# 120 products that nobody reads, appended behind the last transposes of a decoder block

## The chip, the cores and the metric

The kernel runs on one core of a Trainium2 chip. The metric is the device time of one execution in microseconds (us), lower being better. The kernel before took 1650.3 us, the median of three runs (1649.29 to 1653.98).

## What is computed

The reference is one layer of a hybrid decoder block over 512 tokens, 16 meta tokens and a model width of 1024, in float32. Two attention mixers come first; nearly all of the time goes to the second half, a feed-forward part with 16384 single-neuron experts picked by product keys:

```python
q = (xc @ w_q).reshape(PEER_CHUNK, PEER_HEADS, 2, PEER_DQ // 2)
sc = jnp.einsum('chpd,hpkd->chpk', q, sub_keys)
...                                   # the 16 best of 128*128 experts per head and their softmax g
u_sel = u[expert]
v_sel = v[expert]
a = jax.nn.gelu(jnp.einsum('cd,chkd->chk', xc, u_sel), approximate=False) * g
return jnp.einsum('chk,chkd->cd', a, v_sel)
...
h = layer_norm(DEEPNORM_ALPHA * h + y, ln2_g[l], ln2_b[l])
```

The output is the normalised residual stream of the 512 tokens.

## The kernel before

Five engines each run their own list of instructions, written out by hand inside one block, with semaphores between them. TensorE takes most of the work. Every float32 operand is split into two parts of type fp32r: `hi`, the rounded value, and `lo`, the rest. `split_product` (L495 to L497) then makes one product of three: high by low, low by high, high by high, all summed in one bank of PSUM. Weights come in slabs of 128 x 1024, four at a time in a ring: SyncE loads them into `raw`, ScalarE writes `hi` (L482), VectorE writes `lo` (L486). A slab gives 8 such triples, so 24 matmuls.

Of the 528 tokens, 368 (`DENSE`) go through all 16384 experts: 128 slabs of the up weights (`banks[s % RING]`, 128x368 products of `hT_hi` and `hT_lo`), GELU, gates, then 128 slabs of the down weights (products of `act_hi` and `act_lo`). The other tokens gather single expert rows by indirect DMA, and VectorE works on them (L1290, L1300).

The end of TensorE's list is this. The last two slabs are taken output bank by output bank (`expert_values(v, m)` for m from 0 to 7), each followed by a small plain float32 product for the meta and gathered part (L1803) that signals `v_mm`. VectorE then adds the bank to the residual in `acc` (L1415, `y_added`). `turn_result(k)` transposes three 128x128 blocks of `acc` (L1786) into the wide PSUM areas `wide[2]`, `wide[3]` and `wide[0]`. The four `wide` areas are pairs of the eight banks, so `wide[1]` is banks 2 and 3, and no transposed block goes there. After the last transpose TensorE signals `out_turned`.

Behind that signal VectorE does the last layer norm by itself for three blocks of 128 tokens: statistics (L1371), moments (L1374), scaling from PSUM into `tok` (L1382), shift (L1392). ScalarE adds a square root (L829) and GpSimd a correction of its reciprocal (L619 to L623). SyncE sends each block of `tok` to the output (L574, L578) and waits until all has landed. The block's end (shown as L270) is a barrier: each engine drains and reports, GpSimd collects the reports and releases all.

Of the kernel before, what the change touches and what calls it, by code (L numbers as in the profile page):

```python
# [21 lines left out]
P = 128  # L22
D = 1024
SEQ = 512
# [37 lines left out]
DENSE = SEQ - P - EXTRA  # L62
# [87 lines left out]
F16 = mybir.dt.float16  # L150
# [116 lines left out]
def build(nc, x, meta, consts, buckets, outside, norm_cols, b_cols, rel_bias, sinks, w_forget, w_proj, w_merge, w_out,  # L267
          w_pq, subkeys, u_exp, v_exp, u_rows, norm_rows, out):
    ctx = ExitStack()
    with ctx:  # L270
# [1165 lines left out]
        def _(pe):  # L1436
# [373 lines left out]
                last = turn_result(k)  # L1810
            last.then_inc(out_turned, 1)


def constants():

    c = np.zeros((P, C_COLS), np.float32)
    c[:, C_ID:C_ID + P] = np.eye(P)
    c[:, C_MASK:C_MASK + P] = np.where(np.arange(P)[None, :] > np.arange(P)[:, None], NEG, 0.0)
    c[:, C_IOTA:C_IOTA + P] = np.arange(P)
    c[:, C_IOTA16:C_IOTA16 + TOPK] = np.arange(TOPK)  # L1820
    c[:, C_EPS] = EPS
    c[:, C_ONE] = 1.0
    c[np.arange(P), C_SUM + np.arange(P) // PARTS] = 1.0

    dist = 2 * P - 1 - np.arange(3 * P)
    inside = (dist >= 0) & (dist < P)
    d = np.clip(dist, 1, P - 1).astype(np.float32)
    exact = BUCKETS // 2
    large = exact + (np.log(d / exact) / np.log(P / exact) * (BUCKETS - exact)).astype(np.int32)
    bucket = np.where(dist < exact, np.clip(dist, 0, P), np.minimum(large, BUCKETS - 1))  # L1830
    hot = ((np.arange(BUCKETS)[:, None] == bucket[None, :]) & inside[None, :]).astype(np.float32)
    outside = np.repeat(np.where(inside, 0.0, NEG)[None, :], HEADS, axis=0).astype(np.float32)
    return c, hot, outside
# [59 lines left out]
```

## Time and profile before

| what | value |
|---|---|
| runs | 1649.29, 1650.3, 1653.98 us |
| span of the profiled execution, first to last instruction | 1647.4 us |
| TensorE busy | 1607.1 us (98%) |
| VectorE busy | 1333.8 us (81%) |
| ScalarE busy | 739.8 us (45%) |
| mean granted TensorE clock | 0.995 of full |

The times of the runs hold some microseconds outside the span: the median stands 2.9 us above the span of the profiled execution, whose own time within the three is not told apart. In the rows below, PE is TensorE's matmuls, PEld its weight loads, DVE is VectorE, ACT ScalarE, POOL GpSimd, SP SyncE; a "q" behind a name means the engine's sequencer. The duration given for a matmul overlaps the next one's, so the pace of a stream is read from start to start or from a count over a window, not from the duration of one.

### The profile page before, as it was taken

The page shows a single profiled execution, that of the slowest core. Times are in us where ns is not written, and L with a number is a line of the kernel's source. Part 1 is how long each engine was busy: PE and PEld are TensorE (multiplying, and loading weights), DVE is VectorE, ACT ScalarE, POOL GpSimd, SP SyncE. Part 2 cuts the span into 40 slices and gives each one's busy share as a digit, 9 for nine tenths or more (in the row PEclk, how much of TensorE's full clock was granted, in tenths as well). Part 3 has the DMA queues.
Part 4 walks back from the last instruction along what each step waited for, and adds up shares of the span by engine and source line. Part 5 has one row for each costly group of instructions (what it writes and reads, how often), then busy time and mean ns, then how long its engine had stood idle before and what let it go on. Part 6 is the DMA issues. An engine that isn't in the chain of part 4 may idle for free. (4 is left out here: it accounts for less than half of the span.)

```text
span 1647.4 us, 26956 instructions
## 1 busy us (share of the span) xinstructions
PE 1607.1 (98%) x9840; PEld 1487.9 (90%) x9840; DVE 1333.8 (81%) x2850; ACT 739.8 (45%) x1298; POOL 455.8 (28%) x319
## 2 busy tenths in 40 slices
PE   6999999999899999999999999999999999999996
PEld 4897766788788999999999999999999999999996
DVE  4534656565688989999999989769999989898998
ACT  5314644442433535767667744343333333333331
POOL 0000000000011051431233233424554554556740
PEclk9999999999999999999999999999999999999998
DMA  4561111123154596998999899999999999999992
GB/s 150 122 200 39 52 52 52 49 85 98 65 160 135 162 381 209 330 352 255 326 334 341 286 368 340 371 409 378 406 405 405 405 405 403 391 404 400 405 405 102
DMA packets 192500, 438.01 MB, mean 266 GB/s; under 512 B 18744, under 2 KB 102912, under 8 KB 191984
## 3 DMA queue, kind: packets, MB, share of 16 engines
q1 hardware_dynamic: 80928, 226.94, 38.3%
q0 software_dynamic: 44080, 161.06, 26.4%
q10 hardware_dynamic: 67360, 48.28, 8.9%
q8 instruction: 79, 1.29, 0.3%
q14 instruction: 53, 0.43, 0.1%
HBM read 380.08 MB, written 56.13 MB: 265 GB/s over the span
## 5 line engine op out<-in xcount | busy, mean ns | idle before, releaser
L495 PE MATMUL psS<-hT_lo,hi 128*128 128x368 f32 (+2 forms) x1448 | 496.9, 343 | 0.7 <-DVE hT_lo L1111 0.7
L496 PE MATMUL psS<-hT_hi,lo 128*128 128x368 f32 (+2 forms) x1448 | 488.1, 337 | 0.0
L497 PE MATMUL psS<-hT_hi,hi 128*128 128x368 f32 (+2 forms) x1448 | 486.1, 336 | 0.0
L486 DVE TENSOR_TENSOR lo<-raw,hi 128x1024 fp32r<-128x1024 f32 x322 | 393.5, 1222 | 113.2 <-ACT hi L482 105.9
L482 ACT ACTIVATE hi<-raw 128x1024 fp32r<-128x1024 f32 x322 | 339.0, 1053 | 136.5 <-PE psS L497 96.1
L612 POOL DMA_INDIRECT gat<-in_u_rows,idx x144 | 214.7, 1491 | 393.2 <-DVE gat L1290 213.3
L495 PEld LDWEIGHTS psS<-hT_lo,hi 128*128 128x128 f32 x1448 | 272.0, 188 | 23.6 <-issue 11.7
L612 POOL DMA_INDIRECT gat<-in_v_exp,idx x144 | 223.4, 1551 | 228.5 <-DVE gat L1290 146.3
L497 PEld LDWEIGHTS psS<-hT_hi,hi 128*128 128x128 f32 x1448 | 272.2, 188 | 11.6
L496 PEld LDWEIGHTS psS<-hT_hi,lo 128*128 128x128 f32 x1448 | 272.1, 188 | 9.1
L844 ACT ACTIVATE act_hi<-act_t 128x368 fp32r<-128x368 f32 x128 | 65.6, 512 | 289.7 <-DVE act_t L1342 283.1
L495 PE MATMUL psS<-act_lo,hi 128*128 128x368 f32 x512 | 169.4, 331 | 0.0
L496 PE MATMUL psS<-act_hi,lo 128*128 128x368 f32 x512 | 169.2, 331 | 0.0
L497 PE MATMUL psS<-act_hi,hi 128*128 128x368 f32 x512 | 168.5, 329 | 0.0
L1300 DVE SCALAR_TENSOR_TENSOR y_row<-gat,coef,y_row 128x1024 f32<-128x1024 f32 x128 | 164.1, 1282 | 2.6 <-DVE y_row L1300 0.5
L1290 DVE SCALAR_TENSOR_TENSOR gat<-gat,h_row 128x1024 f32<-128x1024 f32 x128 | 154.5, 1217 | 1.5 <-DMA gat<-in_u_rows,idx 1.5
L849 ACT ACTIVATE gelu<-psS 128x368 f32<-128x368 f32 x128 | 61.0, 477 | 192.4 <-PE psS L497 167.3
L496 PEld LDWEIGHTS psS<-act_hi,lo 128*128 128x128 f32 x512 | 96.3, 188 | 0.0
L497 PEld LDWEIGHTS psS<-act_hi,hi 128*128 128x128 f32 x512 | 96.2, 188 | 0.0
L495 PEld LDWEIGHTS psS<-act_lo,hi 128*128 128x128 f32 x512 | 96.2, 188 | 0.0
L495 PE MATMUL psT<-act_lo,hi 128*128 128x368 f32 x256 | 85.6, 334 | 3.5 <-DVE act_lo L1350 3.3
L803 ACT ACTIVATE hotG_lo<-hotAB,gT_lo 128x128 f16<-128x128 f16 x256 | 79.8, 428 | 19.7 <-DVE hotAB L1261 17.6
(337 smaller groups left out, 2562.1 us busy)
## 6 DMA issues: line engine op xcount, KB each, us to landing
raw<-in_u_exp SPq DMA_DIRECT2D x128, 512.0 KB
raw<-in_v_exp SPq DMA_DIRECT2D x128, 512.0 KB
gelu_dram<-gelu ACTq DMA_DIRECT2D x128, 184.0 KB
gates_dram<-gates ACTq DMA_DIRECT2D x92, 256.0 KB
gel_in<-gelu_dram SPq DMA_DIRECT2D x128, 184.0 KB
raw<-in_w_merge SPq DMA_DIRECT2D x24, 512.0 KB
raw<-in_w_proj SPq DMA_DIRECT2D x18, 512.0 KB
gate_even<-gates_dram SPq DMA_DIRECT2D x24, 384.0 KB
```

The costliest lines, as they stand in the source:

```text
L482: nc.scalar.activation(hi[:, n % RING, :], raw[:, n % RING, :], ACT.Copy).then_inc(hi_done, 1)
L486: nc.vector.tensor_tensor(lo[:, n % RING, :], raw[:, n % RING, :], hi[:, n % RING, :].bitcast(F32), ALU.subtract).then_inc(lo_done, 1)
L495: nc.tensor.matmul(out_ap, w_h, x_l, start=start, stop=False)
L496: nc.tensor.matmul(out_ap, w_l, x_h, start=False, stop=False)
L497: return nc.tensor.matmul(out_ap, w_h, x_h, start=False, stop=stop)
L612: nc.gpsimd.indirect_dma_start(out=gat[:, i % GATHERS, :], out_offset=None, in_=u_rows if kind == DOT else v_rows, in_offset=bass.Indirect ...
L803: last = nc.scalar.activation(hotG_lo[:, r, c // 2, :, c % 2], hotAB[:, r, CHUNK // 2 + c // 2, :, c % 2], ACT.Copy, scale=gT_lo[:, at + c ...
L844: nc.scalar.activation(act_hi[:, w % RING, :], act_t[:, w % RING, :], ACT.Copy).then_inc(ahi_done, 1)
L849: nc.scalar.activation(gelu[:, s % RING, :], banks[s % RING][:, 0:DENSE], ACT.Gelu).then_inc(gelu_done, 1)
L1290: V.scalar_tensor_tensor(row, row, 1.0, against, ALU.mult, ALU.mult, accum_out=dots[:, j:j + 1]).then_inc(item_done, 1)
L1300: V.scalar_tensor_tensor(total[:, :], row, coef[:, j:j + 1], total[:, :], ALU.mult, ALU.add).then_inc(item_done, 1)
```

## The change

Behind the last `out_turned` signal, TensorE's list gets 120 more matmuls. They are written to banks 2 and 3, and nobody reads them. Their weights are 128 columns of `lo` slot 0, their moving rows come from `hi` slot 1; both slots hold parts of the last slabs. There is no wait ahead of them and no signal behind them.

```diff
             last.then_inc(out_turned, 1)
 
+            wide_row, narrow_row = hi[:, 1, :], hi[:, 1, :].bitcast(F16)
+            weights, narrow_weights = lo[:, 0, 16:16 + P], lo[:, 0, 16:16 + P // 2].bitcast(F16)
+
+            def unread(w, x, count, chained=False):
+                for r in range(count):
+                    mm(banks[2 if chained else 2 + r % 2][:, 0:x.shape[1]], w, x, start=not chained or r == 0,
+                       stop=not chained or r == count - 1)
+
+            unread(weights, wide_row[:, 16:16 + DENSE], 8)
+            unread(weights, wide_row[:, 16:16 + DENSE], 8, True)
+            unread(narrow_weights, narrow_row[:, 32:32 + DENSE], 8)
+            unread(narrow_weights, narrow_row[:, 32:32 + SEQ], 6)
+            unread(weights, wide_row[:, 16:16 + SEQ], 6)
+            unread(weights[0:P // 2, :], wide_row[0:P // 2, 16:16 + DENSE], 6)
+            for offset in (4, 8, 12, 16, 24, 32, 64, 128):
+                unread(weights, wide_row[:, 16 + offset:16 + offset + DENSE], 6)
+            for offset in (8, 16, 32, 64, 128):
+                unread(lo[:, 0, 16 + offset:16 + offset + P], wide_row[:, 16:16 + DENSE], 6)
```

By form, the 120 are:

| form | count |
|---|---|
| fp32r, 368 columns, each its own sum, banks 2 and 3 in turn | 8 |
| fp32r, 368 columns, one sum over all in bank 2 | 8 |
| f16, 368 columns | 8 |
| f16, 512 columns | 6 |
| fp32r, 512 columns | 6 |
| fp32r, 368 columns, 64 of the 128 partitions | 6 |
| fp32r, 368 columns, moving row 4 to 128 elements further on (8 offsets) | 48 |
| fp32r, 368 columns, weights 8 to 128 elements further on (5 offsets) | 30 |

On TensorE, at the very end of its list, the order of the built program shows the last transposes, then the added rows, then the branch to the block's end:

```order
 L1786 MATMUL psO<-cst,acc 128x128
 L1786 MATMUL psS<-cst,acc 128x128
+L1818 MATMUL psS<-hi,lo 128x368 x24
+L1818 MATMUL psS<-hi,lo 128x512 x12
+L1818 MATMUL psS<-hi,lo 128x368 x84
 L270 UNCONDITIONAL_BRANCH
```

Nothing else moved: the 120 rows are all in the program, ahead of TensorE's branch to the barrier, and the lists of the other engines keep their order.

## Rows read from the trace of the kernel before

**Rows 1.** The page: span, and each engine's busy time, share and instructions.

```profile
span 1647.4 us, 26956 instructions
PE 1607.1 (98%) x9840; PEld 1487.9 (90%) x9840; DVE 1333.8 (81%) x2850; ACT 739.8 (45%) x1298; POOL 455.8 (28%) x319
```

**Rows 2.** The chain that ended last, from 1633 us: start us, us, what.

```profile
1634.08 0.12 PE psS L1786
...
1634.23 1.91 DVE stats L1371 x3
...
1640.38 1.28 DVE tok L1392
1641.66 1.20 DVEq L270
1642.86 1.32 DVE tok L1392 x2
```

**Rows 3.** Timeline, 1640 us to the end: start us, us, engine line.

```profile
1641.69 1.53 SPq L574 DMA_DIRECT2D out<-tok  x2
1643.55 1.08 SPq L578 DMA_DIRECT2D out<-tok  x2
```

**Rows 4.** Instructions of line L270 from 1600 us: durations in ns, first and last start.

```profile
L270 POOLq EVENT_SEMAPHORE  x2: 17/17/17, 1647.2 to 1647.3; - x2
L270 PEldq DRAIN  x1: 755/755/755, 1633.5 to 1633.5; - x1
...
L270 SPq DRAIN  x1: 7/7/7, 1647.2 to 1647.2; - x1
...
L270 PEldq EVENT_SEMAPHORE  x1: 51/51/51, 1647.3 to 1647.3; - x1
```

**Rows 5.** Waits of SyncE's queue from 1600 us: total us, times, longest.

```profile
SPq L270 <- DMA out<-tok: 2.4, 1, 2.4
```

**Rows 6.** Timeline of PE, transposes followed by products, and the last transpose.

```profile
1630.20 0.27 PE L1786 MATMUL psS<-cst,acc 128*128 128x128 f32 x1
1630.23 0.41 PE L495 MATMUL psS<-act_lo,hi 128*128 128x368 f32 x1
1630.48 0.33 PE L496 MATMUL psS<-act_hi,lo 128*128 128x368 f32 x1
...
1633.81 0.27 PE L1786 MATMUL psO<-cst,acc 128*128 128x128 f32 x1
1633.92 0.27 PE L1786 MATMUL psS<-cst,acc 128*128 128x128 f32 x1
```

**Rows 7.** Windows in the stage of the down weights: us, then each engine's busy (x).

```profile
1450.00:1500.00 50.00, 50.00 (x300) 50.00 (x299) 44.26 (x54) 17.40 (x24) 25.16 (x16) 1.00 1.03 405
1500.00:1550.00 50.00, 49.95 (x298) 49.68 (x297) 47.97 (x58) 19.09 (x26) 40.72 (x20) 1.00 1.03 400
```

**Rows 8.** Timeline of PE, the same stage, three products in a row.

```profile
1604.69 0.33 PE L496 MATMUL psS<-act_hi,lo 128*128 128x368 f32 x1
1604.87 0.33 PE L497 MATMUL psS<-act_hi,hi 128*128 128x368 f32 x1
1605.03 0.33 PE L495 MATMUL psS<-act_lo,hi 128*128 128x368 f32 x1
```

**Rows 9.** Timeline of PE, first and last of 23 fp32r products of 512 columns.

```profile
517.23 0.39 PE L496 MATMUL psS<-hT_hi,lo 128*128 128x512 f32 x1
...
522.35 0.39 PE L497 MATMUL psS<-hT_hi,hi 128*128 128x512 f32 x1
```

**Rows 10.** Timeline of PE, a batch of 16 f16 products (first, last) and its neighbours.

```profile
661.48 0.33 PE L497 MATMUL psS<-hT_hi,hi 128*128 128x368 f32 x1
661.65 0.23 PE L1734 MATMUL psO<-hotG_hi,hotAB 128*128 128x128 f16 x1
...
662.52 0.22 PE L1735 MATMUL psO<-hotG_lo,hotAB 128*128 128x128 f16 x1
662.55 0.41 PE L495 MATMUL psS<-hT_lo,hi 128*128 128x368 f32 x1
662.80 0.33 PE L496 MATMUL psS<-hT_hi,lo 128*128 128x368 f32 x1
```

**Rows 11.** Timeline of PE, plain float32 products over 64 partitions.

```profile
148.22 1.13 PE L1599 MATMUL psS<-kaT,qaT 64*128 64x256 f32 x4
```

**Rows 12.** Windows as in rows 7; PEclk is the third number from the end.

```profile
1426.30:1429.80 3.50, 3.50 (x13) 3.50 (x13) 3.50 (x5) 1.06 (x1) 2.06 (x2) 0.51 0.94 360
...
1635.00:1637.96 2.96, 0.00 (x0) 0.00 (x0) 2.89 (x9) 0.30 (x1) 0.00 (x0) 1.00 0.00 0
1637.96:1647.40 9.44, 0.00 (x0) 0.00 (x0) 6.19 (x7) 0.00 (x0) 1.02 (x5) 0.50 0.42 167
```

**Rows 13.** Instructions of line L1382: durations in ns, first and last start.

```profile
L1382 DVE SCALAR_TENSOR_TENSOR tok<-y_row,mv,gain_shift x1: 1276/1276/1276, 1622.3 to 1622.3; 128x1024 f32<-128x1024 f32 x1
L1382 DVE SCALAR_TENSOR_TENSOR tok<-psT,mv,gain_shift x1: 1276/1276/1276, 1636.6 to 1636.6; 128x1024 f32<-128x1024 f32 x1
```

## The prediction, made before the changed kernel was run

> **What bounds the kernel now.** I read the page first. TensorE is busy for 98% of a span of 1647.4 us [rows 1], so it bounds the kernel over nearly all of its length. But the change stands behind TensorE's last useful instruction, and there a share over the whole span tells nothing. So I went to the chain that ended last, for the final 14 us [rows 2]. The last transpose leaves the chain at 1634.20 us (1634.08 + 0.12). From there on VectorE carries it: statistics, scaling, shifts, until 1644.2 us. The reader is to see that no PE piece stands behind 1634.20. SyncE issues the output DMAs from 1641.69 to 1644.63 us [rows 3] and then waits 2.4 us for them to land [rows 5].
>
> The third view is the barrier at the block's end [rows 4]. TensorE's drain began at 1633.5 us and took 755 ns, so it ended at about 1634.25, some 0.05 us after its last transpose (1633.92 + 0.27 = 1634.19 [rows 6]). SyncE's drain came at 1647.2 us, GpSimd's two semaphore steps right behind it, and TensorE's own release at 1647.3 is the last instruction of the span. Two things follow. TensorE reports to this barrier, so its late finish delays everybody. And it now has a slack of about 1647.2 - 1634.25 = 12.95 us there, which the added work must first use up. From the last report to the end of the span is about 0.2 us.
>
> **The change, part by part.** It removes nothing and moves nothing. It adds 120 matmuls with their weight loads to TensorE alone, with no wait ahead and no signal behind. So the question is how long TensorE needs for them, against a slack of 12.95 us.
>
> *fp32r products of 368 columns, 100 of them* (8 + 8 + 6 + 48 + 30). In the stage of the down weights the same kind of product, with a weight load each, comes 298 times in 50.00 us and 300 times in another 50.00 us [rows 7], which is 0.168 and 0.167 us each. I take 0.168: 100 x 0.168 = 16.8 us. Single steps in that stage differ: 0.18 us from 1604.69 to 1604.87 and 0.16 us from there to 1605.03 [rows 8]. In the kernel before such steps mix. An added form repeats one pair of addresses, so it may lie at either end throughout. Bounds: 16.0 to 18.0 us. I take the mean, as 14 different address pairs should mix too. That eight of these form one sum and the others none costs nothing in my sum: the 16 f16 products of rows 10, in pairs, and the sums of 24 in rows 7 run at nearly the same time per column.
>
> *fp32r products of 512 columns, 6.* From 517.23 to 522.35 us lie 22 steps [rows 9]: 5.12 / 22 = 0.233 us. 6 x 0.233 = 1.40 us. Per column that is 0.455 ns, against 0.457 ns at 368 columns, so the cost goes with the columns.
>
> *f16 products, 8 of 368 and 6 of 512 columns.* No f16 product of this width is in the trace. The nearest rows are 128 wide: 15 steps from 661.65 to 662.52 us [rows 10], 0.058 us each, 0.453 ns per column. Scaled by columns this is 0.167 and 0.232 us, so 1.34 + 1.39 = 2.73 us. Part of a step may be fixed and not grow with the columns. If what lies above 128 columns grew only half as fast, the term would be 1.8 us, if f16 were as slow as the slowest fp32r step 2.9 us. I take 2.73, since the fp32r rows scale with the columns in just this way.
>
> *64 of 128 partitions, 6* (counted above at the full-height price). The nearest row over 64 partitions is plain float32: four products of 256 columns in 1.13 us, the last one's tail included [rows 11]; with a tail of about 0.4 us that is 0.24 us a step, 0.95 ns per column. By it the six would cost 6 x 368 x 0.95 = 2.1 us in place of 1.0. The transposes, plain float32 over 128 partitions, take 0.11 us for 128 columns [rows 6], 0.86 ns per column, so the type and not the height looks like the reason. I take no surcharge; bound +1.1 us, and below, nothing points to a gain.
>
> *Switches.* After the last f16 product (662.52) the second fp32r product starts at 662.80 [rows 10]: 0.28 us for a step of f16 and a step of fp32r, 0.058 + 0.168, so 0.05 us extra, once. After transposes the same reading gives 1630.48 - 1630.20 = 0.28 = 0.11 + 0.17 [rows 6], nothing extra. From fp32r to f16 the step is 0.17 [rows 10], nothing.
>
> *Addresses.* In the kernel before, moving rows and weights start at multiples of 16 elements from their tile's start. The offsets 4, 8, 12 and 24 of the moving row (24 products) and 8 of the weights (6 products) don't. The rows show no such product. Bounds: nothing, up to a doubling of these 30, 30 x 0.168 = 5.0 us. I take nothing, the row nearest to them being the same product at another address, where the whole spread is 0.16 to 0.18 us [rows 8].
>
> The sum is 16.8 + 1.40 + 2.73 + 0.05 = 21.0 us. TensorE is free at 1634.20, so its last product is through at 1655.2 us, drained 0.05 us later, and the barrier adds 0.2 us: the span ends at 1655.45 us, 8.05 us above 1647.4. The slack eats 13 of the 21 us; 8 us remain.
>
> *What lies beside it.* VectorE's tail runs while the products run. It reads PSUM areas that the products don't write. Its scaling step took 1276 ns at 1622.3 us, beside a stream of products though from SBUF, and 1276 ns at 1636.6 us with TensorE idle [rows 13], so I cost contention at nothing. It could also grow by 8 us and still be hidden, since the output now lands 8 us before TensorE is done. The DMAs are covered in the same way.
>
> *The clock.* In the kernel before the granted clock stays at 1.00 (2.4 GHz) until 1637.96 and is 0.50 (1.2 GHz) from there, after TensorE had been idle since 1634.2 [rows 12]. With the products TensorE isn't idle, and I expect 1.00 to the end.
>
> *A rule against the row.* A 368-column product took 0.168 us here and a 512-column one 0.233 us [rows 7, 9]. The Trainium skill, "TensorE: Matmul & The Clock Gate", Part 1, says that warm back-to-back matmuls start N / 2.4 GHz plus about 2.5 ns apart. By that rule the products would take 0.156 and 0.216 us, the whole stream 19.4 us, and the result would be 1656.7. The trace does not agree with it for fp32r with a weight load each, so the sum goes by the rows. As a mechanism of this kernel the nearest thing to it is that every form runs at the short step of rows 8, 0.16 us: that would be 1657.5, inside the main case.
>
> **The rivals.**
>
> *The stream is hidden, or nobody waits for it: 1650.3.* To fit in the slack a step would have to take 12.95 / 120 = 0.108 us. The only thing of that pace are the 0.11 us transposes, of 128 columns. That the measured time doesn't include TensorE's end is contradicted by the barrier rows. A mean pace of about 0.149 us would leave an addition of less than 0.3% (4.95 us); the shortest step of rows 8 is 0.16. Chance 0.06. This is the case that ends on the other side.
>
> *Unaligned starts cost extra.* If the 30 products off a multiple of 16 elements take two steps instead of one, the stream is 26.0 us long and the time 1663.3. For it: no row shows such starts. Against it: the small spread of the rows there are. Half of this price would give 1660.8. Chance 0.10 for a price above 2 us.
>
> *The clock falls under the products.* The window from 1426.30 shows 13 products in 3.50 us at a clock of 0.51 [rows 12], 0.27 us each. If it fell at 1637.96 as before, 22 products would be through and 98 left, at 0.27 or up to twice 0.168 us: 10 to 16.5 us more, 1668 to 1675. Against it: rows 7 hold the clock at 1.00 under the same kind of stream. One single dip of 3.4 us would cost some 1.3 us (13 products where 21 would fit). Chance of the long fall 0.03.
>
> *The change doesn't do what it says.* The order of the built program shows all 120 rows, so I give this nothing.
>
> **How the numbers follow.** The forecast is that the stream runs at the trace's pace and its end sets the end: 0.81. It gives 1650.3 + 8.0 = 1658.3 us. What the three runs hold outside the span (2.9 us at the median) I leave as it is. Within this case the pace bounds give -0.8 to +1.2, f16 -1.0 to +0.2, the 64-partition form up to +1.1, and the three runs before lie from -1.0 to +3.7 around their median. Taken together, and with the lower part of the unaligned case, the range is 1656.0 to 1661.8. It leaves out the hidden case and the clock case. A measurement of this kernel can tell about 0.3% (4.95 us) from no change; 8.0 us is 0.49%. Faster by more than that 0.01, within 0.08, slower 0.91.
>
> **What would show it.** In the changed kernel's profile PE must be busy from 1634.0 to about 1655.2 us relative to the same start, with 120 more matmuls at L1818; TensorE's drain, and not SyncE's, must be the last before GpSimd's semaphore steps; the output DMAs must still be issued at about 1641.7 and 1643.6 us; PEclk must stay at 1.00. Each form's steps can be read apart: 0.168 for 368 columns, 0.233 for 512. I am wrong if a form's step lies outside 0.16 to 0.18 us, above all the offsets of 4, 8, 12 and 24, if f16 steps are clearly shorter than 0.167, or if SyncE's drain is still the last.

## The result, and the profile after

The changed kernel takes 1658.26 us, the median of three runs (1657.46 to 1659.45). The ratio to the kernel before is 1.0053, 95% interval [1.0038, 1.0068]. It is slower, by 8.0 us between the medians. That difference alone is a ratio of 1.0048, inside the interval, which spans 6 to 11 us. The forecast was 1658.3 us in a range of 1656.0 to 1661.8.

The profiled execution has a span of 1657.3 us, 9.9 us above the 1647.4 of [rows 1]. That is 1.9 us more than the medians differ by: the profiled execution is the slowest of the three (1659.45 us), and the one of the kernel before was most likely the fastest of its three (see the median below). So the two profiles can't simply be subtracted. The chain that ended last shows where the changed part begins and how long it is (start us, us, what):

```profile
1634.60 0.16 PE psT L1786
1635.95 21.12 PE psS L1818 x120
```

The last transpose of the changed kernel starts at 1635.68 us, against 1633.92 in [rows 6]: 1.76 us of the 9.9 had arisen before the first added product, in code that is the same. The kernel before shows as much from one run to the next: 21 runs of it beside the first experiments lay between 1646.4 and 1653.1 us. What belongs to the change is 9.9 - 1.8 = 8.1 us. The chain now ends with TensorE: behind the transposes it holds nothing but the 120 products, 21.12 us, where [rows 2] held VectorE's statistics, scaling and shifts.

The barrier at the block's end (line L270; durations in ns, first and last start) says the same:

```profile
L270 POOLq EVENT_SEMAPHORE  x2: 17/17/17, 1657.1 to 1657.2; - x2
...
L270 SPq DRAIN  x1: 7/7/7, 1648.9 to 1648.9; - x1
L270 PEldq DRAIN  x1: 3187/3187/3187, 1653.9 to 1653.9; - x1
```

In [rows 4] SyncE's drain was the last report. Now it is there at 1648.9 us, TensorE's drain ends at 1653.9 + 3.187 = 1657.1, and GpSimd's first semaphore step follows at once. SyncE's queue waits 8.3 us for TensorE there, a wait that [rows 5] did not have, behind the same 2.4 us for the output to land:

```profile
SPq L270 <- PEq L270: 8.3, 1, 8.3
...
SPq L270 <- DMA out<-tok: 2.4, 1, 2.4
```

The tail of the other engines is what it was, only hidden. The scaling step next to the stream takes the nanoseconds that it took in [rows 13] with TensorE idle (line L1382, durations in ns):

```profile
L1382 DVE SCALAR_TENSOR_TENSOR tok<-psT,mv,gain_shift x1: 1276/1276/1276, 1638.4 to 1638.4; 128x1024 f32<-128x1024 f32 x1
```

The output DMAs start 7.8 and 9.6 us behind the start of the last transpose (1635.68), as they did in [rows 3] behind 1633.92 (timeline of SP):

```profile
1643.45 1.53 SPq L574 DMA_DIRECT2D out<-tok  x2
1645.31 1.08 SPq L578 DMA_DIRECT2D out<-tok  x2
```

The window over the stream has TensorE's granted clock at 1.00 (third number from the end), where it fell to 0.50 behind the idle TensorE in [rows 12]:

```profile
1635.70:1657.10 21.40, 21.37 (x123) 19.08 (x121) 9.85 (x15) 0.30 (x1) 1.01 (x5) 1.00 0.18 74
```

**The forms one by one.** In the timeline a stretch of equal instructions stands as one row: start, us, count. A row holds what lies in the window asked for, so its count can be lower than that of the whole form. The step is the row's time, less the last one's own duration, by the count less one.

```profile
1635.71 2.91 PE L1818 MATMUL psS<-hi,lo 128*128 128x368 f32 x16
...
1638.79 1.10 PE L1818 MATMUL psS<-hi,lo 128*128 128x368 f16 x6
...
1640.15 1.03 PE L1818 MATMUL psS<-hi,lo 128*128 128x512 f16 x4
...
1641.25 1.31 PE L1818 MATMUL psS<-hi,lo 128*128 128x512 f32 x5
...
1642.49 1.09 PE L1818 MATMUL psS<-hi,lo 64*128 64x368 f32 x5
...
1643.96 13.12 PE L1818 MATMUL psS<-hi,lo 128*128 128x368 f32 x77
```

The own durations are 0.32 to 0.33 us at 368 columns and 0.38 to 0.39 at 512. So f16 steps by (1.10 - 0.32) / 5 = 0.156 us at 368 columns and (1.03 - 0.38) / 3 = 0.217 at 512; fp32r by (1.31 - 0.39) / 4 = 0.230 at 512 and, over the 77 shifted ones, by (13.12 - 0.33) / 76 = 0.168 at 368.

### The profile page after: what moved, and what is told of

Same layout as the page of the kernel before. It is cut to its first block and busy times, and to the rows that moved or that the text cites. A ratio compares the mean times of both kernels' runs of the same rounds, so it can differ in the third digit from the quotient of the medians.

```text
span 1657.3 us, 27196 instructions
## 1 busy us (share of the span) xinstructions
PE 1628.7 (98%) x9960; PEld 1506.9 (91%) x9960; DVE 1333.5 (80%) x2850; ACT 739.6 (45%) x1298; POOL 458.5 (28%) x319
```

## The experiments

All of them build on the changed kernel and put other products in the place of the 120, except where it is said. The first four runs (fewer products, more products, the two on the place of the stream) have 4 to 11 times each; every other run has one, and only its steps and clocks are used. Theory: the time is that of the kernel before, plus the stream's length, less a slack of 13 us; the stream's length is the sum of its steps.

### Fewer and more products

```diff
-            unread(weights, wide_row[:, 16:16 + DENSE], 8)
...
+            unread(weights, wide_row[:, 16:16 + DENSE], 72)
```

> 72 fp32r products of 368 columns behind the last transposes in place of the 120. Theory (slack, then step by step): 72 x 0.1675 = 12.1 us from the last transpose, so TensorE drains about 12.1 + 0.3 us after it, some 0.7 us before SyncE's drain: ratio to before 1.000, within 0.001, and SyncE's drain stays the last before the barrier. Rival (the products also slow VectorE's tail or the output DMAs): the time grows in proportion, 72/120 of the 8 us, +4.8 us, ratio 1.003, with longer steps at L1371, L1382, L1392.

Measured: ratio 1.0002 [0.9991, 1.0013], medians 1650.06 against 1649.59 us. Added work of 12 us costs nothing that can be seen. The drains at the barrier:

```profile
L270 PEldq DRAIN  x1: 3160/3160/3160, 1644.0 to 1644.0; - x1
L270 SPq DRAIN  x1: 7/7/7, 1648.1 to 1648.1; - x1
```

TensorE is through at 1644.0 + 3.16 = 1647.2, 0.9 us before SyncE. The rival, a cost per product through VectorE or the DMAs, would have given 1.003, outside the interval.

The other way, 240 products:

```diff
+            unread(weights, wide_row[:, 16:16 + DENSE], 240)
```

> 240 of the same products. Theory: 240 x 0.1675 = 40.2 us, less 13 us of slack: +27.2 us, 1677.5, ratio 1.0165, granted clock 1.00 to the end. Rival (the clock falls in a long stream of unread products, or the slack isn't a constant 13 us): +34 us or more, or a step above 0.17 us.

Measured: ratio 1.0158 [1.0144, 1.0172], so +23.8 to +28.4 us around 26.1; expected were 27.2. The rival's 34 us are outside. The clock stays at 1.00 over 40 us, and the step is (39.83 - 0.33) / 237 = 0.1667 us. The window over the stream:

```profile
1636.70:1676.70 40.00, 40.00 (x242) 39.82 (x240) 9.85 (x15) 0.30 (x1) 1.02 (x5) 1.00 0.10 40
```

The same stretch in the timeline of PE:

```profile
1636.83 39.83 PE L1818 MATMUL psS<-hi,lo 128*128 128x368 f32 x238
```

Three points, 72, 120 and 240 products, lie on one bent line: flat up to the slack, then with the stream. In all three traces SyncE's drain stands 13.25 us behind the start of the last transpose, as it does in the kernel before, so neither the slack nor the tail of the other engines depends on the stream.

### The same 120 where nothing covers them

One run puts a wait for VectorE's last addition and then the 120 products ahead of the last twelve transposes. Its control is the kernel before with the wait alone.

```diff
                 if m == 5:
                     for k in range(KT // 2):
                         last = turn_result(k)
                     last.then_inc(out_turned, 1)
+            pe.wait_ge(y_added, KT)
...
             for k in range(KT // 2, KT):
                 last = turn_result(k)
             last.then_inc(out_turned, 1)
```

> The same 120 products, but ahead of the last twelve transposes (with a wait for VectorE's last additions first, since banks 2 and 3 are still read until then). Theory: here nothing covers them, so all of the stream counts: about 21 us, 1671.3 to 1672, ratio 1.013. Rival (the 8 us of the change are something else than stream less slack, a cost of the longer program or of the barrier): +8 us here too, ratio 1.005.

> The kernel before with nothing but the wait of the run with the products ahead, its control. The wait ends when VectorE's last addition does; transposes of the last block wait for that anyway, eleven transposes of 0.11 us move behind it: 0 to +1.2 us, ratio 1.000 to 1.0007.

Measured: the wait alone 1.0004 [0.9993, 1.0015], 1650.76 us; the products ahead 1.0142 [1.0127, 1.0158], 1673.08 us. Between the two medians lie 22.3 us, 1 us more than the 21.25 us of the trace from the first product to the first transpose behind them (timeline of PE):

```profile
1634.09 21.41 PE L1815 MATMUL psS<-hi,lo 128*128 128x368 f32 x120 [0.65 <-DVE acc L1415]
...
1655.34 0.27 PE L1786 MATMUL psT<-cst,acc 128*128 128x128 f32 x1
```

The rival's +8 us is far outside the interval. The same stream costs 8 us behind the transposes and 21 to 22 ahead of them; the difference is the slack that VectorE's and SyncE's tail leaves to TensorE.

### Type and width

```diff
+            for width in (512, 448, 368, 320, 256, 192, 128, 64):
+                unread(weights, wide_row[:, 16:16 + width], 12)
+            for width in (512, 448, 368, 320, 256, 192, 128, 64):
+                unread(narrow_weights, narrow_row[:, 32:32 + width], 12)
```

> In place of the 120: 12 products each of 512, 448, 368, 320, 256, 192, 128, 64 columns in fp32r, then the same in f16. Theory A (the fp32r surcharge goes with the columns, 0.455 ns each): 0.233, 0.204, 0.167, 0.146, 0.117, then a floor of about 0.11 us set by the fp32r weight load (the 128-column fp32r products of the kernel before step by 0.108 to 0.111). Theory B (a fixed surcharge of 14 ns on top of columns at 2.4 GHz): 0.227, 0.201, 0.167, 0.147, 0.121. f16: as in the changed kernel 0.216 and 0.156 us at 512 and 368, on by 0.417 ns per column plus 2.5 ns, and no floor of 0.11: 0.056 at 128.

```profile
1635.66 2.45 PE L1818 MATMUL psS<-hi,lo 128*128 128x512 f32 x10
...
1640.78 1.83 PE L1818 MATMUL psS<-hi,lo 128*128 128x368 f32 x10
...
1644.60 1.24 PE L1818 MATMUL psS<-hi,lo 128*128 128x256 f32 x9
...
1648.51 1.17 PE L1818 MATMUL psS<-hi,lo 128*128 128x64 f32 x9
...
1649.97 2.32 PE L1818 MATMUL psS<-hi,lo 128*128 128x512 f16 x10
...
1654.77 1.57 PE L1818 MATMUL psS<-hi,lo 128*128 128x368 f16 x9
...
1660.53 0.67 PE L1818 MATMUL psS<-hi,lo 128*128 128x128 f16 x9
```

| columns | fp32r step, us | f16 step, us |
|---|---|---|
| 512 | (2.45 - 0.39) / 9 = 0.229 | (2.32 - 0.38) / 9 = 0.216 |
| 368 | (1.83 - 0.33) / 9 = 0.167 | (1.57 - 0.32) / 8 = 0.156 |
| 256 | (1.24 - 0.28) / 8 = 0.120 | 0.109 |
| 128 | 0.112 | (0.67 - 0.22) / 8 = 0.056 |
| 64 | (1.17 - 0.27) / 8 = 0.112 | 0.029 |

The f16 steps are a column's time at 2.4 GHz each plus 2.5 ns, at every width, with a weight load for each product. By the Trainium skill, "TensorE: Matmul & The Clock Gate", Part 1, warm matmuls start N / 2.4 GHz plus about 2.5 ns apart: for f16 the trace agrees to the nanosecond (155.8 and 215.8 by the rule), for fp32r it does not. There the surcharge over f16 is 11 ns at 256 and 368 columns and 13 ns at 512. Theory A (with the columns) gave 0.117 and 0.233 for the ends, theory B (a fixed 14 ns) 0.121 and 0.227: the measured 0.120 and 0.229 lie between, nearer to B. Neither is shown as it stands. The floor of 0.112 us is: from 192 columns down the fp32r step stays at 0.111 to 0.112 us, while the f16 step goes on falling. That the fp32r weight load sets this floor is argued from its records: in the run of the next section they last 188, 162, 135 and 108 ns at 128, 96, 64 and 32 columns of weights, 0.83 ns a column, and 128 columns at that pace are 107 ns.

### Is it the weight load that slows the fp32r row?

```diff
+            for cols in (128, 96, 64, 32):
+                for r in range(12):
+                    mm(banks[2 + r % 2][0:cols, 0:DENSE], weights[:, 0:cols], wide_row[:, 16:16 + DENSE], start=True, stop=True)
...
```

The same loop follows for the f16 operands.

> 12 products each with 128, 96, 64 and 32 columns of weights, moving row 368 columns, in fp32r and then in f16. Theory A (reading a 4-byte row costs more by itself): 0.167 us throughout in fp32r. Theory B (the row's reads collide with the next product's weight load): the surcharge over the 0.156 us of f16 shrinks with the load, 0.167, 0.164, 0.161, 0.158 us. f16: 0.156 throughout.

The rows for 64 and for 32 weight columns:

```profile
1636.60 1.83 PE L1823 MATMUL psS<-hi,lo 128*64 128x368 f32 x10
...
1638.59 1.80 PE L1823 MATMUL psS<-hi,lo 128*32 128x368 f32 x10
```

Steps of 0.167 us at 128, 96 and 64 columns of weights and (1.80 - 0.33) / 9 = 0.163 at 32; f16 0.156 throughout. Halving the weight load takes nothing off the surcharge, and a quarter of it leaves two thirds. Theory A, the row itself, holds for most of it, though neither theory had the 0.163; why a 4-byte row costs 11 ns more stays open.

### Addresses

```diff
+            for shift in (0, 32):
+                for offset in (0, 8, 16, 24, 32, 48, 64, 96, 128, 256):
+                    unread(lo[:, 0, 16 + shift:16 + shift + P], wide_row[:, 16 + offset:16 + offset + DENSE], 8)
```

> Moving row shifted by 0, 8, 16, 24, 32, 48, 64, 96, 128, 256 elements, 8 products each, first with the weights where they were, then with the weights 32 elements further on. In the changed kernel the mean step was 0.1665 us at a shift of 0 and 0.173 us with either the row or the weights 32 further on. Theory A (what counts is the distance between row and weights): with both 32 further on the step is back at 0.1665, and 64 and 128 with the weights shifted give 0.173. Theory B (the address of each counts by itself): both 32 further on give 0.173 or more.

The row for a moving row 32 further on in this run, and the one for weights 32 further on in the changed kernel:

```profile
1636.99 1.71 PE L1818 MATMUL psS<-hi,lo 128*128 128x368 f32 x9
...
1654.05 1.02 PE L1818 MATMUL psS<-hi,lo 128*128 128x368 f32 x5
```

That is (1.71 - 0.33) / 8 and (1.02 - 0.33) / 4, both 0.173 us. With the weights in place a row shifted by 32 or 96 elements stepped by 0.173 us, as it had in the changed kernel at 32. With the weights 32 further on, no row did: 0.168 at 32, 0.166 at 0, 64, 128 and 256. Theory A failed on 64 and 128, theory B on 32. And (weights 32, row 0) gave 0.166 us here and 0.173 in the changed kernel. Offsets off a multiple of 16 elements, 8 and 24, cost nothing special: 0.168 and 0.169. So the forms were repeated in one stream:

```diff
+            for shift, offset in ((0, 0), (32, 0), (0, 0), (0, 32), (32, 0), (0, 32), (32, 32), (0, 32), (0, 256), (32, 0), (0, 0)):
+                unread(lo[:, 0, 16 + shift:16 + shift + P], wide_row[:, 16 + offset:16 + offset + DENSE], 12)
```

> 12 products for each of (weight shift, row shift) in elements: (0,0) (32,0) (0,0) (0,32) (32,0) (0,32) (32,32) (0,32) (0,256) (32,0) (0,0). The step at (32,0) was 0.173 us in the changed kernel and 0.166 us in the run over both shifts. Theory A (addresses set it): every repeat of a form gives the same step again. Theory B (the pattern depends on how the stream was entered, so on the form before): repeats of (32,0), or of (0,32), differ among each other by up to 0.007 us. Either way no step outside 0.160 to 0.175 us.

Three stretches of it, at (32, 0), (0, 32) and (32, 0) again:

```profile
1636.71 1.99 PE L1818 MATMUL psS<-hi,lo 128*128 128x368 f32 x11
...
1638.71 2.16 PE L1818 MATMUL psS<-hi,lo 128*128 128x368 f32 x12
...
1640.70 1.99 PE L1818 MATMUL psS<-hi,lo 128*128 128x368 f32 x11
```

All eleven stretches step by 0.165 to 0.167 us, (1.99 - 0.33) / 10 = 0.166 for instance; within this run the repeats agree, as theory A had it, but the 0.173 of the two other runs isn't there for either form. The same pair of addresses has run at two paces, so the address alone doesn't set it. Theory B, the form before, isn't excluded: in both runs at 0.173 us the row shifted by 32 came behind one shifted by 24, and no stretch here repeats that. What sets the pace stays open. For a sum it matters little: no stretch of like fp32r products of 368 columns at clock 1.00 had a mean step outside 0.163 to 0.174 us.

### Changes of height and of type

```diff
+            def by_turns(pairs, count):
+                for r in range(count):
+                    w, x = pairs[r % 2]
+                    mm(banks[2 + r % 2][:, 0:x.shape[1]], w, x, start=True, stop=True)
...
+            by_turns((full, full), 16)
+            by_turns((full, half), 24)
+            by_turns((half, half), 16)
+            by_turns((full, (weights, wide_row[:, 16:16 + SEQ])), 24)
+            by_turns((full, (narrow_weights, narrow_row[:, 32:32 + DENSE])), 24)
```

> Five streams of fp32r products of 368 columns: 16 full height; 24 by turns full and half height (128 and 64 partitions); 16 half height; 24 by turns 368 and 512 columns; 24 by turns fp32r and f16. In the changed kernel each of the two changes of height cost about 0.195 us over the plain steps. Theory A (each change of height costs it): steps of 0.167 + 0.195 = 0.36 us in the second stream, 0.166 in the third. Theory B (a cost of the first load of new weights, paid once): 0.167 throughout, +0.2 us once at each new stream. The other two by turns: 0.200 and 0.162 us on the mean, no surcharge.

By turns at full clock, by turns at the lower one, and half height alone at the lower one:

```profile
1637.76 5.51 PE L1824 MATMUL psS<-hi,lo 64*128 64x368 f32 x15
...
1644.87 3.08 PE L1824 MATMUL psS<-hi,lo 64*128 64x368 f32 x5
...
1648.07 4.49 PE L1824 MATMUL psS<-hi,lo 64*128 64x368 f32 x14
```

As long as the clock was up, the steps by turns between 128 and 64 partitions were 0.357 to 0.369 us, (5.51 - 0.43) / 14 = 0.363 on the mean: each change of height costs about 0.195 us, as theory A had it. fp32r and f16 by turns came to 0.169 us on the mean where 0.162 was expected, 368 and 512 columns to 0.199 once the clock was up again. What neither theory had is the clock (windows; PEclk is the third number from the end):

```profile
1637.50:1643.38 5.88, 5.88 (x18) 2.96 (x17) 5.84 (x7) 0.30 (x1) 1.02 (x5) 1.00 0.01 5
1643.38:1652.80 9.42, 9.42 (x25) 6.83 (x25) 1.61 (x3) 0.00 (x0) 0.00 (x0) 0.50 0.41 164
1652.80:1657.04 4.24, 4.24 (x13) 3.76 (x13) 0.00 (x0) 0.00 (x0) 0.00 (x0) 0.50 0.00 0
```

Within the stretch of turns the granted clock fell to 0.50, and the steps by turns went to (3.08 - 0.67) / 4 = 0.603 us, those of half height to (4.49 - 0.51) / 13 = 0.306. In these windows PE is busy for the whole time. What the busy share hides is told by the count, 18 products in 5.88 us, which at 0.167 us each would fill 3.0, and by the weight loads, busy for 2.96 us of it.

Which pairs pay for a change, and what the halves do side by side:

```diff
+            for pair in ((full, part(0, 32)), (part(0, 64), part(0, 32)), (part(0, 64), part(64, P))):
+                unread(*full, 32)
+                for r in range(12):
+                    w, x = pair[r % 2]
+                    mm(banks[2 + r % 2][:, 0:DENSE], w, x, start=True, stop=True)
```

> Three stretches of 12 products by turns, each behind 32 full-height ones: 128 with 32 partitions; 64 with 32 partitions; partitions 0 to 63 with 64 to 127, on banks of their own. Theory A (the next weights can't be loaded while a product of another height that shares rows with it runs): +0.195 us a step in the first two, 0.36 us, and in the third the two halves run side by side, a pair in 0.167 to 0.22 us. Theory B (any change of the operands' partitions costs it): 0.36 us in all three.

```profile
1640.28 4.30 PE L1829 MATMUL psS<-hi,lo 128*128 128x368 f32 x12
...
1651.62 3.69 PE L1829 MATMUL psS<-hi,lo 64*128 64x368 f32 x10
...
1664.82 1.00 PE L1829 MATMUL psS<-hi,lo 64*128 64x368 f32 x10
```

128 with 32 partitions: 0.361 us a step, from the end of the first product (0.33 us long) to the end of the last, (4.30 - 0.33) / 11. 64 with 32: 0.362. Partitions 0 to 63 with 64 to 127: ten products in 1.00 us, a pair every 0.162 to 0.170 us, its two starts 3 to 4 ns apart. All three came out as theory A had them, and theory B is refuted: a change from one half of the rows to the other costs nothing. But the pairs that paid changed their height and shared rows, both at once, and the pair that didn't pay did neither. Whether the shared rows or the change of height alone costs the 0.195 us isn't shown; 64 with 32 partitions on separate rows would tell. The granted clock fell in this run too, at 1645.0 us behind the first stretch of turns for 3.4 us, and at 1655.3 us, near the end of the second, for 6.8 us; the steps given are from before each fall. The Trainium skill, "TensorE: Matmul & The Clock Gate", Part 3, says that packed tiles start about 4 ns apart, and the trace agrees (3 to 4 ns). It also says that a weight load overlaps running matmuls only where the row groups differ, and beside it that a load into the background weight buffer is pulled ahead too. The first sentence by itself is too strict for this stream, whose equal-height products follow each other at 0.167 us with a load record of 0.188 us each.

### What lets the clock fall

100 products of half height, with no change between them:

```diff
+            unread(weights, wide_row[:, 16:16 + DENSE], 16)
+            unread(weights[0:P // 2, :], wide_row[0:P // 2, 16:16 + DENSE], 100)
+            unread(weights, wide_row[:, 16:16 + DENSE], 32)
```

> 16 full-height, 100 half-height (64 partitions), 32 full-height fp32r products of 368 columns. In the run by turns the granted clock fell to 0.50 at 1643.4 us, 5.9 us into the stretch of turns, and stayed there through a plain half-height stretch. Theory A (the idle time between matmuls at each change of height is what let it fall): a plain half-height stream steps by 0.166 us at clock 1.00 throughout, 100 take 16.6 us. Theory B (products over 64 partitions count for less): the clock falls inside this stretch and its steps go to 0.307 us.

```profile
1634.00:1650.70 16.70, 16.70 (x100) 16.50 (x100) 7.23 (x8) 0.12 (x1) 1.01 (x5) 1.00 0.24 95
```

The clock stayed at 1.00 and the step at 0.167 us: the low height by itself didn't let it fall. The other side of theory A, products so narrow that their columns fill a small part of each step:

```diff
+            unread(weights, wide_row[:, 16:16 + DENSE], 16)
+            unread(weights, wide_row[:, 16:16 + P // 2], 160)
+            unread(weights, wide_row[:, 16:16 + DENSE], 32)
```

> 16 fp32r products of 368 columns, 160 of 64 columns, 32 of 368. The 64-column ones step by 0.112 us (the weight load's pace, as 12 of them did), of which the columns fill 0.027 us: TensorE mostly waits for weights with no change of height, 160 x 0.112 = 17.9 us. Theory A (idle time between matmuls lets the clock fall): clock 0.50 within this stretch, and the weight loads, and with them the steps, either stay at 0.112 us or double. Theory B (only changes of height or low height do it): clock 1.00 throughout.

Windows, before and after the fall:

```profile
1636.40:1641.64 5.24, 5.24 (x49) 5.24 (x48) 5.21 (x6) 0.30 (x1) 1.01 (x5) 1.00 0.00 0
1641.64:1665.50 23.86, 23.86 (x114) 23.86 (x114) 2.23 (x3) 0.00 (x0) 0.00 (x0) 0.50 0.17 67
```

The timeline of PE, in part of each:

```profile
1636.74 4.63 PE L1818 MATMUL psS<-hi,lo 128*128 128x64 f32 x40
...
1644.65 20.67 PE L1818 MATMUL psS<-hi,lo 128*128 128x64 f32 x96
```

The weight loads, before and after it (count, busy us, mean ns of one):

```profile
L1818 PEld LDWEIGHTS psS<-hi,lo 128*128 128x128 f32 x38 | 4.3, 192 | 0.0
...
L1818 PEld LDWEIGHTS psS<-hi,lo 128*128 128x128 f32 x109 | 23.4, 333 | 0.0
```

The clock fell at 1641.64 us with no change of height anywhere, and came back to 1.00 only at 1668.9, in the stretch of 368 columns behind. Theory B is refuted, and the fall came as theory A had it. What the two falls have in common is that the columns fill only a part of each step (0.167 of 0.363 us, 0.027 of 0.112 us) while PE shows 100%; that this idle time is what lets the clock fall is the reading that fits both, not a thing that a trace shows. The steps went from (4.63 - 0.27) / 39 = 0.112 to (20.67 - 0.4) / 95 = 0.213 us, and the load records from 192 to 333 ns: the fp32r weight load, too, takes longer at the lower clock.

## Why the prediction was right, and where a term was off

The sum, term by term. The stretches are read from the starts in the timeline above, with the array free at 1635.68 + 0.11 = 1635.79 us:

| term | predicted, us | measured, us |
|---|---|---|
| 100 fp32r products of 368 columns | 16.8 | 16.8 |
| 6 fp32r products of 512 columns | 1.40 | 1.39 |
| 14 f16 products | 2.73 | 2.55 |
| switches | 0.05 | 0.39 |
| stream | 21.0 | 21.1 |
| slack | 12.95 | 12.9 |
| last drain to the end of the span | 0.2 | 0.2 |

*The bound.* That TensorE's end is waited for, and has 13 us of slack, held in mechanism and number: the drains of the changed kernel show the order turned round, 72 products are hidden, and the same 120 ahead of the transposes cost all of their 21 to 22 us. The slack now: SyncE's drain at 1648.93, TensorE's transposes done at about 1636.0.

*fp32r at 368 columns.* Taken from the count of 298 in 50 us, it held to 0.1 us over 100 products. The mean over address pairs was the right choice and the bounds of 16.0 to 18.0 were never near.

*f16.* This term was mis-sized, as the prediction thought it might be: f16 steps clearly under 0.167 us were one of its own signs of being wrong. I scaled the 128-wide step of 58 ns by the columns, since fp32r rows scale like that. Per column the measured steps are 0.42 ns and not 0.453: the 128-wide step has a fixed part, and the wider ones follow the rule of the Trainium skill, "TensorE: Matmul & The Clock Gate", Part 1, N / 2.4 GHz plus about 2.5 ns. The rule that I set aside for fp32r, rightly, was the better price for f16; it costs 0.18 us.

*Switches.* The step that failed. I priced the change to 64 partitions and back at nothing, looking only at its steady pace, where the row at hand suggested a surcharge per product. The steady pace is that of full height (0.166 us), but each of the two changes costs about 0.195 us: from 1641.25 to 1642.49 lie five steps of 0.231, 1.155 us, plus 0.085; from 1642.49 to 1643.96 seven of 0.1665, 1.165 us, plus 0.305. The 0.05 us that I did price, from f16 back to fp32r, was not there. A likely reason, which no run tests by itself: 58 ns of f16 at 128 columns can't hide an fp32r weight load of 0.11 us, 216 ns at 512 columns can. The two misses, -0.18 and +0.34, partly cancel. This is why the stream is so close; each term alone was not that good. That the time is met to 0.1 us is luck besides: against the median of the 21 runs of the kernel before (1649.59 us) the changed kernel costs 8.7 us, and the interval of the ratio spans 6 to 11 us.

*Unaligned starts.* At nothing: right, for 4, 8, 12 and 24 elements of the row and 8 of the weights.

*The clock.* At 1.00 to the end: right, for the reason given, but only by what these forms are. Under a stretch of changes by turns and under one of narrow products it fell, with PE at 100% busy.

*The median.* Runs listed with their spans (1650.2 us for a span of 1648.3, 1671.9 for 1670.0, 1679.0 for 1677.1) stand 1.8 to 2.0 us above it, and the profiled run of the changed kernel 2.15. So of the 2.9 us between the median and the profiled span before, about 1.9 lie outside the span and 1.0 is that the profiled run was shorter than the median one (1647.4 + 1.9 = 1649.3, the fastest of the three). Adding the 8.0 to the median was right; adding it to the span plus 1.9 would have given 1657.3.

## What to carry to other kernels

Work behind the last useful instruction of an engine is free up to the slack that this engine has at the closing barrier, and counts in full from there: read the drains at the barrier, not the busy share. Price a TensorE stream by the count of like products in a window, per type; a fixed part of a short step must not be scaled with the columns, and the transitions between forms need a price of their own. Group TensorE products by height: each change of height, on rows that both products use, cost 0.195 us here, more than a whole 368-column product, while two half-height products on separate halves and banks ran in the time of one.

## What the runs showed of the hardware

- fp32r products of 64 to 192 columns with a weight load each all stepped by 0.111 to 0.112 us; f16 ones went down to 0.029 us at 64 columns.
- At full clock an fp32r product of 256 to 512 columns takes 11 to 13 ns more than an f16 one. At the clock of 0.50 it did not: the half-height steps of 0.306 to 0.307 us for 368 columns are 368 / 1.2 GHz with nothing on top.
- The granted clock fell to 0.50 under streams in which PE was busy throughout: with 368-column products by turns of height (a window with 18 products in 5.88 us), and with 64-column products every 0.112 us. It did not fall in 40 us of 368-column products, nor in 16.6 us of half-height ones.
- The fp32r weight load took longer at that clock: its records went from 192 to 333 ns, and narrow products stepped by 0.213 in place of 0.112 us.
- One and the same pair of addresses stepped by 0.166 us in one run and by 0.173 in another; the cause stays open.
